# Scores of the first attention issued one step earlier, and the last q tiles put before the last k tiles

## The diff under test

It has four parts.

1. **Order of stage X.** The last five jobs were v8, q7, k7, q8, k8 and become v8, q7, q8, k7, k8. The end of stage X on the other engines follows: k8's norm moves into step 0 of the attention, on VectorE behind the first softmax, on ScalarE (its eviction) behind the first exponentials.
2. **Reload of h.** It may start when q8's product is done, and each chunk waits only for the saves of the tiles that it covers.
3. **First step.** Three half-jobs instead of one stand in step 0, between the first scores and the transposes of k8; the scores of step 1 follow those. The other 45 half-jobs are spread over steps 1 to 31 (`halves_A`).
4. **Scores a step ahead.** In step u the scores of u+1 are issued behind the half-jobs of step u and before the transposes of step u-1.

```diff
 PT = NP_TOK // P
 AT_FIRST, AT_LAST = 2, 6
+FIRST_A = 3
...
     add("X", [("rows", k, t) for t in range(NMEM // P) for k in ("mk", "mv")]
         + [("rows", "v", 0)]
-        + [("rows", k, x) for r in range(PT + 1) for k, x in (("v", r + 1), ("q", r), ("k", r)) if x <= PT])
+        + [("rows", k, x) for r in range(PT - 1) for k, x in (("v", r + 1), ("q", r), ("k", r))]
+        + [("rows", k, x) for k, x in (("v", PT), ("q", PT - 1), ("q", PT), ("k", PT - 1), ("k", PT))])
...
 def halves_A(u):
-    n, steps = len(STAGE["A"]), H * PT
-    return [(STAGE["A"][x // 2], x % 2) for x in range(2 * n * min(u, steps) // steps, 2 * n * min(u + 1, steps) // steps)]
+    n, steps = 2 * len(STAGE["A"]), H * PT
+    begin = [0] + [FIRST_A + (n - FIRST_A) * x // (steps - 1) for x in range(steps)]
+    return [(STAGE["A"][x // 2], x % 2) for x in range(begin[u], begin[u + 1])] if u < steps else []
...
-            hv_wait_full(sp, STAGE["X"][-2])
-            sp.wait_ge(x_saved, 16 * (2 * PT + 1))
+            hv_wait_full(sp, Q_JOBS[-1])
             for c, (c0, cw) in enumerate(CH):
+                sp.wait_ge(x_saved, 16 * min(2 * -(-(c0 + cw) // P), 2 * PT + 1))
                 if c:
                     sp.wait_ge(h_in, 64 * c)
...
-            pe.wait_ge(tr_free, TRN["norm", K_JOBS[-2]] + 1)
+            pe.wait_ge(tr_free, TRN["norm", Q_JOBS[-1]] + 1)
             hv_wait_free(pe, V_JOBS[-1])
             for u in range(STEPS_A + 1):
                 jobs = halves_A(u)
-                if u < NU:
-                    scores(u)
-                    if u == 0:
-                        norm_transposes(STAGE["X"][-1])
+                if u == 0:
+                    scores(0)
+                    for n, half in jobs:
+                        heavy(n, half)
+                    norm_transposes(STAGE["X"][-1])
+                    scores(1)
                 elif u == NU:
...
                 if 1 <= u <= NU:
                     for n, half in jobs:
                         heavy(n, half)
+                    if u + 1 < NU:
+                        scores(u + 1)
                     pe.wait_ge(a_ready, u)
                     weights_transposed(u - 1, 0)
...
-                else:
-                    for n, half in jobs:
-                        heavy(n, half)
...
-            norm_evict(STAGE["X"][-1])
...
                 if u < NU:
                     exps(u)
+                    if u == 0:
+                        norm_evict(STAGE["X"][-1])
                     for n in jobs:
                         columns(n)
...
+                if n == STAGE["X"][-1]:
+                    break
                 heavy(n)
...
                 if u == 0:
+                    heavy(STAGE["X"][-1])
                     lambdas()
```

More of the change, by code:

```diff
@@ L470, in hybrid_step @@
         V_JOBS = [n for n in STAGE["X"] if JOBS[n][1] == "v"]
-        K_JOBS = [n for n in STAGE["X"] if JOBS[n][1] == "k"]
+        Q_JOBS, K_JOBS = ([n for n in STAGE["X"] if JOBS[n][1] == k] for k in "qk")
         MK_JOBS = [n for n in STAGE["X"] if JOBS[n][1] == "mk"]
```

## What the kernel has to compute

```python
h = rmsnorm(x, norm_x)
proj = h @ w_in                       # aq, ak, av, az, gq, gk, gv, ... side by side
aq = rmsnorm(aq.reshape(B, T, 4, 2, 64), g_qa)
ak = rmsnorm(ak.reshape(B, T, 4, 2, 64), g_ka)
# per block of 128 queries:
s = einsum('bqhcd,bkhcd->bhcqk', qi, k) * scale + alibi bias, causal
p = softmax(s)
a = p[:, :, 0] - lam * p[:, :, 1]
out = einsum('bhqk,bkhd->bqhd', a, v)
```

## Baseline

| | before |
|---|---|
| median of three executions | 1394.39 us (1391.78 to 1397.62) |
| the profiled execution | 1391.08 us, of which the span of the profile is 1389.0 |
| TensorE (PE) busy | 1318.5 us, 95% of the span |
| VectorE busy | 554.6 us, 40% |
| ScalarE busy | 411.5 us, 30% |
| GpSimd busy | 192.6 us, 14% |
| mean granted TensorE clock | 0.986 of full speed |

### One profiled run, no edit

One profiled execution on the slowest core, in us unless ns is written; L12 is line 12 of the kernel. 1 busy time (PEld: TensorE's weight loads), 2 busy tenths in 40 slices (PEclk: granted clock), 3 DMA queues, 4 the chain that ended last, 5 costly groups with the idle time before them and its releaser, 6 DMA issues. The chain is left out here.

```text
span 1389.0 us, 19365 instructions
## 1 busy us (share of the span) xinstructions
PE 1318.5 (95%) x7684; PEld 1084.9 (78%) x7684; DVE 554.6 (40%) x1187; ACT 411.5 (30%) x968; POOL 192.6 (14%) x236
## 2 busy tenths in 40 slices
PE   5799998999989799999999999999999999999998
PEld 2366666877767576988878879879999989998586
DVE  2523433454444412566675335334433333222321
ACT  1423322455454424133232222333232222112110
POOL 0011112212110000111121110002222221111000
PEclk9999999999999999999999999999999999999999
DMA  9422114411201602221212152001245455110122
GB/s 315 151 83 91 46 53 136 129 58 37 70 29 34 236 33 61 100 99 45 68 49 63 48 168 63 24 17 56 67 141 161 149 177 214 46 46 31 61 101 66
DMA packets 98042, 125.80 MB, mean 91 GB/s; under 512 B 9970, under 2 KB 69042, under 8 KB 97442
## 3 DMA queue, kind: packets, MB, share of 16 engines
q1 hardware_dynamic: 87986, 94.52, 21.4%
q0 software_dynamic: 9968, 30.06, 6.3%
HBM read 95.06 MB, written 29.49 MB: 90 GB/s over the span
## 5 line engine op out<-in xcount | busy, mean ns | idle before, releaser
L994 PE MATMUL heavy<-h_hi,wg_lo 128*128 128x364 f32 (+1 forms) x936 | 308.4, 330 | 0.0
L994 PEld LDWEIGHTS heavy<-h_hi,wg_lo 128*128 128x128 f32 x936 | 177.2, 189 | 0.0
L1575 ACT ACTIVATE arena<-heavy 128x364 f32<-128x364 f32 (+1 forms) x108 | 51.0, 473 | 395.8 <-PE heavy L994 395.7
L992 PE MATMUL heavy<-h_hi,wz_hi 128*128 128x364 f32 (+1 forms) x360 | 124.2, 345 | 3.1 <-DVE arena L2038 2.8
L2058 DVE SCALAR_TENSOR_TENSOR arena<-arena,heavy 128x364 f32<-128x364 f32 (+1 forms) x72 | 38.3, 532 | 211.6 <-PE heavy L994 149.4
L993 PE MATMUL heavy<-h_lo,wz_hi 128*128 128x364 f32 (+1 forms) x360 | 119.1, 331 | 0.0
L992 PE MATMUL heavy<-h_hi,wg_spare 128*128 128x364 f32 (+1 forms) x288 | 98.8, 343 | 0.0
L1041 PE MATMUL heavy<-arena 128*128 128x512 f32 (+1 forms) x208 | 96.7, 620 | 1.9 <-DVE arena L2088 1.9
L993 PE MATMUL heavy<-h_lo,wg_spare 128*128 128x364 f32 (+1 forms) x288 | 95.0, 330 | 0.0
L992 PEld LDWEIGHTS heavy<-h_hi,wz_hi 128*128 128x128 f32 x360 | 68.4, 190 | 18.2 <-issue 14.0
L2193 DVE CUSTOM_DVE_ANT_0 arena<-arena,scores 128x128 f32<-128x128 f32 (+7 forms) x64 | 45.7, 752 | 88.7 <-PE scores L1145 88.6
(11 more groups left out here) (317 smaller groups left out, 2724.3 us busy)
## 6 DMA issues: line engine op xcount, KB each, us to landing
arena<-w_in SPq DMA_DIRECT2D x40, 512.0 KB, 4.0
arena<-w_in SPq DMA_DIRECT2D x5, 2048.0 KB, 9.7
arena<-x_prompt SPq DMA_DIRECT2D x16, 512.0 KB, 4.5
arena<-w_branch SPq DMA_DIRECT2D x24, 256.0 KB, 4.4
kept<-arena POOLq DMA_DIRECT2D x32, 182.0 KB, 2.2
out<-arena POOLq DMA_DIRECT2D x20, 256.0 KB, 2.3
h_kept<-x_hi POOLq DMA_DIRECT2D x16, 256.0 KB, 3.2
arena<-cache_k_a SPq DMA_DIRECT2D x16, 256.0 KB, 3.1
```

The lines of the kernel that those rows point to most:

```text
L992: nc.tensor.matmul(out, a_hi, b_hi, start=first and x == 0, stop=False)
L994: last = nc.tensor.matmul(out, a_lo, b_hi, start=False, stop=final and x == len(terms) - 1)
L1575: out = nc.scalar.activation(tanh[m % 2][:, 0:cw], bank[:, 0:cw], ACT.Tanh, scale=0.5)
```

## Measured

The kernel now needs 1.5% less time.

The changed kernel takes 1372.92 us (median of four runs, 1369.18 to 1375.55), the kernel before 1393.09 us (four runs, 1391.52 to 1397.62): a ratio of 0.985 with a 95% interval of 0.983 to 0.9871. Its profiled execution took 1370.99 us, with a span of 1368.9 us.

What follows compares the result with a forecast made beforehand. TensorE, busy 95% of the span, bounds the kernel, so only its pauses and clock can be won back. Gains of 12.7 + 0.6 + 6.3 + 2.8 = 22.4 us give 1372.0 us, range 1364 to 1383.

Steps and rivals of the forecast that it cites:

- The sum: Whole kernel: gains of 12.7, 0.6, 6.3 and 2.8 us, together 22.4 us.
- the way in: Stage X into attention: pauses for h's chunks and k8's norm go except 0.8 us, winning 6.3 us.
- the signs that the prediction named for being right: Transpose pauses under 3 us, none above 0.6 from 234 to 256, clock 1.00, earlier third chunk and last column product.
- The attention's pauses: TensorE before the weights' transposes: 12.7 of 14.2 us on VectorE's combine go, plus 0.6 us of waits on ScalarE.
- The reason given: Widest attention steps: VectorE's 4.2 us nearly covered by TensorE's half-job and scores, 4.2 us; 0.1 to 0.25 us stay.
- the late second map: Widest steps: second map's scores wait until VectorE has read the previous one, 0.35 us after the first may start.
- Its own arrivals: Entering attention: h's chunks at 230.2, 237.6, 245.0, side_lo at 235.5, k8's norm covered by three half-jobs; small waits remain.
- The clock: TensorE's clock falls behind long pauses on entering and within the attention disappear, winning 1.4 + 1.4 = 2.8 us.
- The doubt about the second fall: Attention's clock fall, 415 to 420 us, need not occur in every execution; its part lies between 0 and 1.4 us.
- Rival 1: Attention: ten single-half-job steps keep 0.8 us pauses for combine, 6.8 us more than counted: 1379 us; chance 0.15.
- Rival 2: Entering attention: late side_lo, h or bank holds the first half-job, eating 6.3 us: 1378 us; chance 0.13.
- Rival 3: Attention scores: a head's two maps no longer run side by side, 27 us slower: 1399 us; chance 0.04.

Runs made afterwards that it cites:

- the scores alone: Kernel before, with only the scores of step u+1 put behind the half-jobs of step u: 1376.04 us, ratio 0.9871.
- the way in alone: Changed kernel with the scores put back to the start of their own step: 1395.43 us, ratio 1.001.
- the way in unobstructed: Changed kernel, scores at their own step's start, most low weights subtracted on VectorE, first az eviction not waiting for k8's store: 1386.89 us, ratio 0.9951.

## Looking back

### Why the prediction came out right

**The sum was right because two errors cancelled.** Foreseen were 22.4 us; the profiled span is 20.1 shorter and the section 21.7. But the division was wrong: the scores alone won 18.0 us where 14.7 were foreseen, the way in on top of them 3.7 where 7.7 were. That these cancel is luck. Of the signs that the prediction named for being right, two failed: the pauses before the weights' transposes are 6.4 us in all and not under 3, and three from 234 to 256 us are above 0.6.

**The attention's pauses (12.7 and 0.6 us, with half of the clock's 2.8)** were too small. The experiment with the scores alone shows 18.0 us: 13.8 of the 14.2 us on the combine, some 1.4 for the clock's second fall, nothing for ScalarE (1.2 us of its pauses in the earlier trace rows and in this run), and about 1.9 that no bracket shows; together 17.1. Each bracket begins at the end of the matmul before, which is 0.33 us long, while without a wait the next starts 0.17 us after that one's start (in this run at 273.52 and 273.69): a pause hides another 0.16 us, and about twelve went. The reason given (VectorE's 4.2 us against TensorE's 4.2) held: the widest steps but the last have no bracket left, and the late second map costs 0.54 us at the step shown. Over all steps the score groups are busy 41.6 us, 39.8 before: 1.8 us, close to the 1.2 and 0.3 that were foreseen as pauses. With the scores alone they are busy 41.4 us, so 2.5 us of the 18.0 are still to be found. The starts of the single matmuls give an estimate: between 260 and 436 us before, and 260 and 419 us in this run, the three hand-overs of a step that has no pause (from transposes or values to scores, to the half-job, to the transposes) took 0.21, 0.38 and 0.18 us on average before, and in the new order (to the half-job, to the scores, to the transposes) 0.03, 0.26 and 0.38, about 0.1 us less a step and 3 us over all. The prediction did not have this gain, and no run tests it alone.

**The way in (6.3 us and 1.4 of the clock)** is the step that failed in size: on top of the scores it was worth 3.7 us. Its own arrivals were right: no pause for a chunk, for side_lo or for the norm. The prediction's sentence that failed is "The two extra half-jobs of the first step are taken from later ones; matmuls, DMAs and evictions keep their number, so nothing is added." The number was kept, but not the place: which step a subtraction on GpSimd meets changed, and with it whether TensorE has 24 matmuls or 12 to cover a VectorE that is held. With the scores alone, VectorE is held just as long:

```profile
274.69 2.58 DVE L2202 TENSOR_SCALAR nmx<-mx 128x2 f32<-128x2 f32 x1
```

and TensorE has two half-jobs beside it, until 277.37 us:

```profile
273.27 0.41 PE L992 MATMUL heavy<-h_hi,wz_hi 128*128 128x360 f32 x1
...
277.37 0.92 PE L1145 MATMUL scores<-arena 64*128 64x384 f32 x4
```

The trace of the kernel before has the hold too, in step 7, costing nothing:

```profile
273.35 2.09 DVE L2199 TENSOR_SCALAR nmx<-mx 128x2 f32<-128x2 f32 x1
```

I read VectorE's rows of the widest steps alone, and a group's mean over 32 such instructions hides a few of 2 us. The second omission is the store: the prediction listed what TensorE waits for, but not that VectorE's first az eviction waits for k8's store, which starts only after k8's norm.

**The clock (2.8 us)** came out as said: 1.00 from 234 to 445 us. The way in alone shows the other side, a fall to 0.72 behind a pause of 3.13 us. The doubt about the second fall was right too: behind a pause of 2.07 us the clock fell in the kernel before (0.74) and with the way in alone (0.83 from 415 to 425), and did not with the way in unobstructed (1.00).

**The rivals.** Rival 1 (pauses of 0.8 us in ten steps) did not occur where it was placed. Rival 2 named the wrong cause, late side_lo or h, but its effect was half there: the way in's gain was partly taken back by waits further on. Rival 3 stayed at 0.54 us in the step shown and 1.8 us in all; brought about in full it cost 38.6 us.

### What to carry to other kernels

Where engines are coupled by a plan, a moved piece of work must be followed to every engine that works beside it: ask which step each side job of GpSimd or a store will now meet, and how much TensorE has there to cover it. Look for single instructions many times longer than their kind before a change; they are costs that are covered now and may not be afterwards. And test the parts of a change one by one and together: a right sum can hide two wrong terms.

### What was not expected of the hardware

- VectorE's instruction on 128x2 values, usually 0.17 us, took up to 2.58 us beside one subtraction of GpSimd on SBUF tiles and 2.91 us beside four pieces in a row, and ended with GpSimd's work; the softmax operation that reads scores from PSUM kept its 0.68 us.
- Two score products of half height side by side take as long as one (1.99 and 1.98 us for 1024 columns).
- A pause behind a half-job costs about 0.16 us more than its bracket says, worked out from the rows: its matmuls follow each other at 0.17 us and are recorded with 0.33.
